# Sample tokens of a retention and sparse-attention layer: state update in one pass, state reads, logits and values in column groups

**Trace summary.** One profiled execution on the slowest core, in us unless ns is written; L12 is line 12 of the kernel. 1 busy time (PEld: TensorE's weight loads), 2 busy tenths in 40 slices (PEclk: granted clock), 3 DMA queues, 4 the chain that ended last, 5 costly groups with the idle time before them and its releaser, 6 DMA issues.

```text
span 1281.8 us, 21857 instructions
## 1 busy us (share of the span) xinstructions
PE 1210.8 (94%) x9169; PEld 1138.5 (89%) x9169; DVE 609.0 (48%) x1174; ACT 447.6 (35%) x765; POOL 580.3 (45%) x255
## 2 busy tenths in 40 slices
PE   2799999998999999999999999999999998999995
PEld 2799997454999999999999989999999997999995
DVE  6400003898995995899995214334251416001013
ACT  5132224765133433334323324242424242223232
POOL 3455556141233342233526485556556355354450
PEclk8899999999999999999999999999999997999998
DMA  5234435174133222222432334534352422622313
GB/s 198 67 99 131 131 110 179 69 268 138 59 107 99 66 67 91 77 67 71 110 103 66 101 91 131 137 91 132 102 153 64 134 67 76 241 70 95 98 33 133
DMA packets 152769, 138.56 MB, mean 108 GB/s; under 512 B 4584, under 2 KB 144984, under 8 KB 151000
## 3 DMA queue, kind: packets, MB, share of 16 engines
q1 hardware_dynamic: 144976, 110.97, 28.8%
q0 software_dynamic: 6976, 22.03, 5.3%
q10 hardware_dynamic: 736, 4.39, 0.9%
HBM read 127.01 MB, written 10.34 MB: 107 GB/s over the span
## 4 chain that ended last, share of the span: by engine, by line
PE 78%; DVE 8%; POOL 5%; DMA 3%; issue 3%; ACT 2%; DVEq 0%; ACTq 0%; POOLq 0%
PE bank L1315 23%; PE bank L1316 22%; PE bank L1317 22%; PE bank L1333 4%; DMA kx<-in_cache_kidx,pidx 3%; DVE bm L996 2%; POOL Wl L777 1%; PE bank L1480 1%; PE bank L1498 1%; POOL rowf L825 1%; PE bank L1640 1%; DVE cand L1062 1%; DVE top L1058 1%; DVE besti L1060 1%; PE bank L1526 1%
## 5 line engine op out<-in xcount | busy, mean ns | idle before, releaser
L1315 PE MATMUL bank<-Hh,Wh 128*128 128x260 f32 (+1 forms) x2496 | 734.1, 294 | 17.7 <-POOL Hl L871 5.6
L1316 PE MATMUL bank<-Hl,Wh 128*128 128x260 f32 (+1 forms) x2496 | 724.8, 290 | 0.0
L1317 PE MATMUL bank<-Hh,Wl 128*128 128x260 f32 (+1 forms) x2496 | 723.9, 290 | 0.0
L777 POOL TENSOR_TENSOR Wl<-Wraw,Wh 128x2048 fp32r<-128x2048 f32 x84 | 386.3, 4599 | 497.4 <-ACT Wh L461 497.0
L1315 PEld LDWEIGHTS bank<-Hh,Wh 128*128 128x128 f32 x2496 | 474.5, 190 | 30.0 <-issue 12.7
L1316 PEld LDWEIGHTS bank<-Hl,Wh 128*128 128x128 f32 x2496 | 474.9, 190 | 1.9 <-issue 1.9
L1317 PEld LDWEIGHTS bank<-Hh,Wl 128*128 128x128 f32 x2496 | 475.1, 190 | 0.0
L461 ACT ACTIVATE Wh<-Wraw 128x2048 fp32r<-128x2048 f32 (+1 forms) x86 | 162.6, 1892 | 393.2 <-PE bank L1317 393.0
L1257 DVE TENSOR_TENSOR Y<-Y,bank 128x512 f32 (+1 forms) x16 | 10.4, 684 | 164.3 <-PE bank L1333 164.3
L980 DVE COPY QS<-mix 128x128 f32<-128x128 f32 x1 | 0.3, 275 | 153.5 <-ACT mix L467 153.5
L1194 DVE TENSOR_TENSOR vx<-bank,eye 8x1024 f32<-8x1024 f32 x8 | 9.7, 1212 | 99.1 <-PE bank L1333 99.0
(11 more groups left out here) (219 smaller groups left out, 1208.6 us busy)
## 6 DMA issues: line engine op xcount, KB each, us to landing
Wraw<-in_w_in SPq DMA_DIRECT2D x36, 1024.0 KB, 5.2
Wraw<-in_w_in SPq DMA_DIRECT2D x64, 512.0 KB, 5.1
Wraw<-in_w_out SPq DMA_DIRECT2D x16, 1024.0 KB, 5.5
XT<-in_x_prompt ACTq DMA_DIRECT2D x4, 1024.0 KB, 8.5
sp__96<-in_state_ret SPq DMA_DIRECT2D x8, 512.0 KB, 4.1
out<-sp__96 SPq DMA_DIRECT2D x8, 512.0 KB, 5.1
Y<-in_x_prompt SPq DMA_DIRECT2D x1, 4096.0 KB
out<-Y SPq DMA_DIRECT2D x4, 1024.0 KB
```

Of the source, the lines that this page charges most:

```text
L777: nc.gpsimd.tensor_tensor(Wl[:, a, :, :], Wraw[:, a, :, :], Wh[:, a, :, :].bitcast(F32), ALU.subtract).then_inc(w_lo, 1)
L1315: mm(bank[i][:, 0:w], wh, Hh[:, kk, s], start=(a == 0 and k == 0), stop=False)
L1316: mm(bank[i][:, 0:w], wh, Hl[:, kk, s], start=False, stop=False)
L1317: last = mm(bank[i][:, 0:w], wl, Hh[:, kk, s], start=False, stop=(a == 1 and k == KC - 1))
```

**Starting point.**

| what | value |
|---|---|
| median of 3 runs | 1285.46 us (1284.99 to 1287.97) |
| profiled execution | 1283.6 us, span 1281.8 us |
| mean granted TensorE clock | 0.978 |
| TensorE busy | 1210.8 us (94%), 9169 matmuls |
| VectorE, ScalarE, GpSimd busy | 609.0, 447.6, 580.3 us |
| chain that ended last, by engine | PE 78%, DVE 8%, POOL 5%, DMA 3%, issue 3%, ACT 2% |

**Reference program.**

```
# retention, 8 heads of 128: the chunk has one token
s_new[h] = exp(log_g[h]) * s_prev[h] + outer(k[h], v[h])        # 128 x 128, an output
o_r[h]   = group_norm(q[h] @ s_new[h])                          # as the reference's inner + cross
# sparse attention: 8 query heads in 2 groups of 4, K and V of 256 selected cache rows
logits = einsum('cgd,kcd->cgk', q, k_g) * 128 ** -0.5
o_a    = einsum('cgk,kcd->cgd', softmax(logits), v_g)
hs = hs + concat(o_r * g_ret * silu(g_r), o_a * silu(g_a)) @ w_out
```

**Patch.** The keys and values of the 8 sample tokens are placed three times in a padded tile of 72 columns (at 0, 32 and 64), transposed, rounded to float32r, and in one of the three groups the rounding error is put in place of the high part. One float32r matmul over 72 rows then makes high times high, high times low and low times high. The state read takes a 32-column window of a zero-padded query as weights and the state as moving operand, with sample tokens 2j and 2j+1 in column group j, so that each head adds into other rows of one accumulated tile `OSn`. Logits and values are laid out in the same way, one column group for each pair of token and key head; softmax runs over 128 rows instead of 16, values accumulate in `SVn`, and the gates of all sample tokens are applied in head 7. The tables `ptb`, `QB` and `sidf` move to other places.

```diff
# ScalarE
                             if half:
+                                nc.scalar.activation(pads[:, 1, :]...[:, 0:9:4, :], bank[i][:, HALF - NS:HALF]..., ACT.Copy).then_inc(vp_done, 1)
                             ins = nc.scalar.activation(vT[:, s], src, ACT.Copy)
...
-                act.wait_ge(ros_mm, h + 1)
-                nc.scalar.activation(OS[:, h, :], bank[5][:, 0:NS], ACT.Copy).then_inc(os_ev, 1)
...
-                nc.scalar.activation(kns[:, :], bank[5][0:NS, 0:P], ACT.Copy, scale=SCALE).then_inc(kn_ev, 1)
+                nc.scalar.activation(kst[:, :], bank[5][0:G3, 0:P], ACT.Copy, scale=SCALE)
+                nc.scalar.activation(raws[64:G3, :], bank[5][64:G3, 0:P], ACT.Copy, scale=SCALE).then_inc(kn_ev, 1)
...
                 nc.scalar.activation(vn[:, :, :]..., bank[7][:, :], ACT.Copy).then_inc(vn_ev, 1)
+                act.wait_ge(vn_tr, 2 * h + 2)
+                nc.scalar.activation(vst[:, :], bank[5][0:G3, 0:P], ACT.Copy)
+                nc.scalar.activation(raws[32:40, :], bank[5][32:40, 0:P], ACT.Copy).then_inc(vs_ev, 1)
# GpSimd, in rotary(h, t)
+                if t == 0:
+                    nc.gpsimd.tensor_tensor(pads[:, 0, :]...[:, 0:9:4, :], XS[:, 0, T:NT]..., XW[:, 0, T:NT]..., ALU.add).then_inc(kp_done, 1)
+                else:
+                    nc.gpsimd.tensor_tensor(QZ[:, :, 31:32], XS[:, 1, T:NT]..., XW[:, 1, T:NT]..., ALU.add).then_inc(qz_done, 1)
# VectorE
+            v_.memset(pads[:, :, :], 0.0)
+            v_.memset(QZ[:, :, :], 0.0).then_inc(pads_zero, 1)
             gate(6)
             logits(7)
-            link(v_.memset(QB[:, :], 0.0))
-            v_.tensor_copy(QB..., mix[:, 0:NH, T:NT]...).then_inc(qb_ready, 1)
+            link(v_.memset(QB[:, :, :], 0.0))
+            for j in range(4):
+                ins = v_.tensor_copy(QB[:, 4 * j:4 * j + 4, NG * j:NG * j + NG]..., mix[:, 0:NH, T + 2 * j:T + 2 * j + 2]...)
...
+            def keep_states_out(h):
+                dve.wait_ge(ros_mm, h + 1)
+                if h:
+                    dve.wait_ge(os_ev, h)
+                    v_.tensor_tensor(OSn[:, :], OSn[:, :], bank[5][:, 0:P], ALU.add).then_inc(os_ev, 1)
+                else:
+                    v_.tensor_copy(OSn[:, :], bank[5][:, 0:P]).then_inc(os_ev, 1)
...
-                dve.wait_ge(vn_tr, 2 * h + 2)
+                dve.wait_ge(kn_ev, 2 * h + 2)
+                v_.tensor_tensor(kst[64:G3, :], raws[64:G3, :], kst[64:G3, :].bitcast(F32), ALU.subtract)
+                dve.wait_ge(vs_ev, h + 1)
+                link(v_.tensor_tensor(vst[32:40, :], raws[32:40, :], vst[32:40, :].bitcast(F32), ALU.subtract))
                 dve.wait_ge(rot_done, 2 * h + 2)
-                v_.tensor_tensor(vx[:, :, :], bank[5][0:NS, 0:P]..., eye[:, :]..., ALU.mult).then_inc(vx_ready, 1)
+                dve.wait_ge(kp_done, h + 1)
+                dve.wait_ge(qz_done, h + 1)
+                v_.tensor_tensor(vx[:, :, :], vst[:, :].bitcast(F32)..., eye[:, :]..., ALU.mult).then_inc(vx_ready, 1)
# TensorE, outputs(h)
                 pe.wait_ge(sn_ready, 2 * h + 2)
-                for b in range(NS):
-                    last = mm(bank[5][:, b:b + 1], sp_[:, b, :], kq[:, 1, T + b:T + b + 1], start=True, stop=True)
+                pe.wait_ge(qz_done, h + 1)
+                for r in range(2):
+                    at_ = 31 - (2 * h + r)
+                    for j in range(4):
+                        last = mm(bank[5][32 * j:32 * j + 32, 0:P], QZ[:, 2 * j + r, at_:at_ + 32], sp_[:, 2 * j + r, :],
+                                  start=(r == 0), stop=(r == 1), tile_position=(0, 32 * j))
# sample_logits(j)
-                    last = mm(bank[7][0:16, 0:SELS], QB[:, 80 * j + 16 * m:80 * j + 16 * m + 16],
-                              skT[:, m // 2, SELS * (m % 2):SELS * (m % 2) + SELS], start=(m == 0), stop=(m == 3))
+                    last = mm(bank[7][32 * m:32 * m + 32, 0:SELS], QB[:, 4 * j + m, :],
+                              skT[:, m // 2, SELS * (m % 2):SELS * (m % 2) + SELS], start=True, stop=True,
+                              tile_position=(0, 32 * m))
# sample_value(j)
-                        last = mm(bank[7][:, 32 + NG * m:32 + NG * m + NG], vg[:, 2 * i + half, P * c:P * c + P],
-                                  spT[:, half, NG * m:NG * m + NG], start=(half == 0), stop=(half == 1))
+                        last = mm(bank[7][32 * m:32 * m + 32, SELS:SELS + P], spT[:, half, 32 * m:32 * m + 32],
+                                  vg[:, 2 * i + half, P * c:P * c + P], start=(half == 0), stop=(half == 1),
+                                  tile_position=(0, 32 * m))
# head loop
-                turn(bank[5][0:NS, 0:P], kq[:, 0, T:NT]).then_inc(kn_tr, 1)
+                pe.wait_ge(kp_done, h + 1)
+                turn(bank[5][0:G3, 0:P], pads[:, 0, :]).then_inc(kn_tr, 1)
...
                 if h == HP + 5:
-                    pe.wait_ge(so_mix, 4)
+                    pe.wait_ge(so_acc, 4)
+                    pe.wait_ge(rn_mix, h)
+                    turn(bank[6][:, 0:P], SVn[:, :]).then_inc(so_tr, 1)
...
-                turn(bank[5][0:NS, 0:P], vT[:, T:NT]).then_inc(vn_tr, 1)
+                pe.wait_ge(vp_done, h + 1)
+                turn(bank[5][0:G3, 0:P], pads[:, 1, :]).then_inc(vn_tr, 1)
+                if h == HP + 5:
+                    pe.wait_ge(so_mix, 2)
...
-                    mm(bank[(5, 7)[j]][:, :], kns[:, :], vx[:, 4 * j:4 * j + 4, :]..., start=True, stop=True)
+                    mm(bank[(5, 7)[j]][:, :], kst[:, :], vx[:, 4 * j:4 * j + 4, :]..., start=True, stop=True)
```

More of the change, by code:

```diff
@@ L72 @@
 NLATE = NT - P
+G3 = 72
 def build(nc, x_prompt, x_sample, cache_k, cache_v, cache_kidx, state_ret, page_table, norm_g, w_in,
@@ L97, in build @@
         ctri = sb("ctri", [P, P])
-        eye = sb("eye", [NS, NS])
+        eye = sb("eye", [G3, NS])
         gains_T = sb("gains_T", [P, KT + NH])
@@ L136, in build @@
         gn, o = place("gn", [KT + NH, P], F32, o)
+        ptb, o = place("ptb", [P, NS, PAGES], I32, o)
         scores, o = place("scores", [NS * SEC, SKEY + 4], F32, 0)
@@ L174, in build @@
         skT, o = place("skT", [P, 2, 512], F32, o)
-        sprob, o = place("sprob", [16, SELS], F32, o)
-        spT, o = place("spT", [P, 2, 16], F32, o)
+        sprob, o = place("sprob", [P, SELS], F32, o)
+        spT, o = place("spT", [P, 2, P], F32, o)
         o = max(o, after_kaT)
         XS, _ = place("XS", [P, 2, NT], F32, o)
-        vx, _ = place("vx", [NS, NS, P], F32, o)
+        vx, _ = place("vx", [G3, NS, P], F32R, o)
         XW, o = place("XW", [P, 2, NT], F32, o + 8 * NT)
-        kq, o = place("kq", [P, 2, NT], F32, o)
+        kq, o = place("kq", [P, 2, T], F32, o)
         vT, o = place("vT", [P, NT], F32, o)
@@ L189, in build @@
         sp_, o = place("sp_", [P, NS, P], F32, o)
-        kns, o = place("kns", [NS, P], F32, o)
-        sidf, _ = place("sidf", [NS, SELS], F32, o)
+        QB, o = place("QB", [P, NS * NKV, 32], F32, o)
+        QZ, o = place("QZ", [P, NS, 64], F32, o)
+        kst, o = place("kst", [G3, P], F32R, o)
+        vst, o = place("vst", [G3, P], F32R, o)
+        raws, o = place("raws", [G3, P], F32, o)
+        pads, o = place("pads", [P, 2, G3], F32, o)
+        OSn, o = place("OSn", [P, P], F32, o)
+        SVn, o = place("SVn", [P, P], F32, o)
+        sidf, _ = place("sidf", [NS, SELS], F32, at["bterm"][0])
         van, o = place("van", [P, 5, NKV * P], F32, at["vT"][0])
@@ L240, in build @@
         sl_max = sem("sl_max"); sl_exp = sem("sl_exp"); sp_ready = sem("sp_ready"); spt_tr = sem("spt_tr"); spt_ev = sem("spt_ev")
-        so_mm = sem("so_mm"); so_mix = sem("so_mix"); m_hi = sem("m_hi"); m_lo = sem("m_lo_even"); m_lo2 = sem("m_lo_odd")
+        so_mm = sem("so_mm"); so_acc = sem("so_acc"); so_tr = sem("so_tr"); so_mix = sem("so_mix")
+        pads_zero = sem("pads_zero"); kp_done = sem("k_pad_done"); vp_done = sem("v_pad_done"); qz_done = sem("q_windows_done"); vs_ev = sem("vs_ev"); m_hi = sem("m_hi"); m_lo = sem("m_lo_even"); m_lo2 = sem("m_lo_odd")
         y_res = sem("y_res"); y_tr = sem("y_tr"); y_add = sem("y_add"); y_sq = sem("y_sq"); y_gain = sem("y_gain"); y_rs = sem("y_rs")
@@ L516, in evacuate @@
                                 act.wait_ge(vn_tr, 2 * h)
+                            if half:
+                                nc.scalar.activation(pads[:, 1, :].rearrange("p (g x) -> p g x", x=8)[:, 0:9:4, :],
+                                                     bank[i][:, HALF - NS:HALF].unsqueeze(1).to_broadcast([P, 3, NS]),
+                                                     ACT.Copy).then_inc(vp_done, 1)
                             ins = nc.scalar.activation(vT[:, s], src, ACT.Copy)
@@ L702, in _ @@
                     act.wait_ge(sl_max, h - HP)
-                    nc.scalar.activation(sprob[:, :], sprob[:, :], ACT.Exp, bias=st4[0:16, 33:34],
-                                         accum_out=st4[0:16, 34:35]).then_inc(sl_exp, 1)
```

(119 more changed lines are left out.)

5 lines of the change are left out of this document (1 added, 4 removed).

**Forecast.** TensorE, never idle in the windows read between 775 and 1052 us, was taken as the bound. Savings of 17.3 us, less additions of 1.5, 0.5, 0.5 and 0.5 us, left net 14.3 us: 1271.5 us, range 1265 to 1279.

**After the run.** The edit saved 1.2% of the run time.

| | before | after |
|---|---|---|
| median | 1285.22 us | 1270.14 us |
| range | 1283.89 to 1287.97 us | 1268.79 to 1271.21 us |
| ratio, with its 95% interval | | 0.9883 (0.9869 to 0.9897) |
| profiled execution, span | 1283.6, 1281.8 us | 1270.5, 1268.7 us |

The account below looks back on a forecast made before the run.

Parts of the forecast that it names:

- Four column groups run together: Sample tokens' logits, reads and values: groups overlap, giving about 0.45 us for logits and 0.6 us for reads and values.
- Reads count five times, 5.5 us: State reads in column groups save 1.1 us a head, counted for five heads only.
- Logits and values, 10.0 us: Column groups save 1.4 us a head on logits and 1.1 us on values, four heads each.
- The update's operand is late, so it gives 0.45 us a head and not 1.45: State update, four heads: one pass instead of four, but its later operand leaves a gain of 0.45 us per head.
- its two terms: State update in each head: TensorE waits about 1 us for the operand, then one pass takes about 0.45 us.
- Head 2 costs 0.5 us more, for two small additions on GpSimd: Two small GpSimd additions ahead of the row gathers cost 0.5 us.
- VectorE's new work costs 1.5 us at head 0, and what head 0 saves is lost: New memsets and copies ahead of VectorE's top-k cost 1.5 us; savings on heads 0 and 1 vanish in waits.
- A further 1.0 us at the end: ScalarE's copies ahead of the last weight conversion cost 0.5 us, transposing the values in head 7 another 0.5 us.
- its way to the other side: Groups fail to overlap, the update's longer chain costs 2 us per head over 4 heads: near 1291 us; slower 0.02.

**Why the prediction was right in its result.**

Forecast were 1271.5 us, 14 us less than before; measured were 1270.1 us, 15.1 us less. The main cause is the column groups. TensorE is busy for all of 260 us in heads 3 to 6 of the kernel before (775 to 1035 us), so what its work there loses, the kernel gains; and state reads fell from 1.68 to 0.57 us, logits from 1.83 to 0.57 us and values from 1.68 to 0.57 us. With all three put back and only the one-pass update left, the kernel took 1285.2 us (ratio to before 1.0001, 0.9991 to 1.0012). With the update put back and the groups left, it took 1270.9 us, 0.8 us more than the whole change. So the groups carry the gain. The one-pass update gives 0.5 to 0.7 us in each of heads 3 to 6 and loses part or all of that in head 2: with it alone, heads 4 to 6 took 59.0 or 59.1 us each against 59.7 before, and head 2 took 63.7 us against 60.1.

- **Four column groups run together.** Right. The forecast put logits at 0.45 us and reads and values at 0.6 us, from a row where eight passes of 512 columns took 1.06 us (a pass is one record of the trace); all came to 0.57 us, so the logits were 0.12 us dearer than forecast. The logits show it alone: they are eight passes of 256 columns before and after. The Trainium skill, "TensorE: Matmul & The Clock Gate", in its section on why this matters for your kernels, advises for outputs of few rows to let each land in a column group of its own, so that the matmuls run at the same time. The trace agrees: 16 passes of 128 columns in 0.57 us are 0.036 us apiece, where a pass of 128 columns alone took 0.11 us in this kernel.
- **Reads count five times, 5.5 us.** Right: with the reads alone put back the kernel took 1275.3 us, so they are worth 5.2 us. **Logits and values, 10.0 us.** Right: 9.9 us, as the difference between the kernel with all three put back (1285.2 us) and that with the reads alone (1275.3 us).
- **The update's operand is late, so it gives 0.45 us a head and not 1.45.** Right, though its two terms were off. The operand is the diagonal product, VectorE's product of the values with a diagonal of ones; TensorE cannot start the update before it is there. In heads 1 and 3 to 6 TensorE stood about 0.9 us, then needed 0.73 us and not 0.45 us for the two matmuls; together 1.6 us against 1.91 us. With the chunk behind it, that is 0.5 to 0.6 us a head: from the outputs of one head to those of the next, in heads 4 to 6, it was 55.7 or 55.8 us, and 56.3 us with the update alone put back. The forecast spoke of one pass instead of four; in the trace four became two. With the operand made sooner (the padded values copied first, one copy left out) and every matmul the same, the kernel took 1264.8 us, 5.3 us less; the two profiled executions show 3.4 of these. So the wait is the larger part of what the update still costs.
- **Head 2 costs 0.5 us more, for two small additions on GpSimd.** The additions cost what was forecast: from VectorE's statistics at the start of the head to GpSimd's last conversion of weights it is 41.2 us against 40.7. The step failed in what it put at nothing: the chain of the update meets that conversion. The subtraction of 8x128 elements took 3.76 us in place of 0.28 us, and TensorE went on 2.1 us after its weights were ready. In the kernel before, this place waited for the weights alone, since the diagonal product read from PSUM.
- **VectorE's new work costs 1.5 us at head 0, and what head 0 saves is lost.** Missed. The diagonal product there came 1.0 us later than TensorE's own delay explains, 0.4 us of it for the larger memset and the copies ahead of the top-k and 0.6 us for two subtractions; the padding's memsets, 0.7 us, lay where VectorE next waited for TensorE anyway. From the start of the product to the next chunk it then was 2.01 us and not 3.25, so 1.2 us came back: 0.3 us less in all and not 1.5 more. Head 1 also kept its 1.6 us, which the forecast had written off.
- **A further 1.0 us at the end**, for ScalarE's copies and the transposition of the values. Missed: from head 7's transposes to the end it was 0.5 us less. GpSimd's last conversion did begin later, 3.6 us after the transposes and not 2.9, but to the last wait for GpSimd's work it is 33.8 us in both kernels, and the cost does not show there. The 0.6 us behind it are in the next stretch of the output projection, which took 22.2 us at a mean granted clock of 0.94 against 22.8 us at 0.91.

That the sum came within 1.1 us of the result after about 1270 us is partly luck. Its parts make 14.3 us less; the two traces, from the values' transposes of head 0 on, have 16.8 us less. Against the forecast's terms head 0 is 1.8 us better, head 1 1.6 us and the end 1.5 us, head 2 is 1.8 us worse and heads 3 to 7 are 0.6 us worse (16.7 for 17.3); and in the stages ahead of the heads, which the forecast left out, the trace after is 3.7 us longer. Two of its figures are also not what its terms give: 14.3 us less than 1285.46 us are 1271.2 us, and its way to the other side ends near 1291 us only if the 2 us of longer chain are taken less the 1.45 us that the passes save.

Of the wait in head 2 the Trainium skill, "SBUF — State Buffer", says in its section on the two separate sides that VectorE and GpSimd share a pair of ports as an exclusive lock, which a VectorE operation with two inputs in SBUF needs while GpSimd reads SBUF. The runs agree: as long as both inputs of the subtraction lay in SBUF it took 3.76 us, with one of them in PSUM 0.28 us in the midst of GpSimd's work, and then the product behind it, with two in SBUF, took 5.07 us instead of 1.22 us.

Left open: why the stages ahead of the heads took 3.7 us longer in the profile after. 3.2 us are there at the first attention logits, where TensorE had waited 2.6 us longer for gathered index keys; only one profile of each kernel was compared, and that the moved tables have a part in it was not tested. Nor was the one-pass update tried with a product that stays clear of GpSimd in head 2. An estimate of what that could give: 2.1 us by TensorE's wait there, 1.3 us by comparison with the kernel that has only the update put back, whose head 2 took 61.3 us against 62.6.

**What to carry to other kernels.**

Where TensorE is never idle, count small matmuls by the time that they occupy in the chain, not by their arithmetic: eight matmuls of one column took 1.68 us, and the same product with the small operand as weights in column groups 0.57 us. It is the groups that save here: the logits, eight passes of 256 columns before and after, went from 1.83 to 0.57 us. Fewer passes help only as far as their operand is there: write down the chain that makes the operand (here two copies, a subtraction and a product, behind a third copy) beside the matmuls that hide it. When an operand moves from PSUM to SBUF on VectorE, look for GpSimd work at that time, since an operation that was free of it before can then take as long as GpSimd's.

**What the runs showed of the hardware.**

- A VectorE operation of 0.28 us with both inputs in SBUF took 3.76 us under a GpSimd operation of 4.51 us; the same with one input in PSUM took 0.28 us. An operation on 128x4 elements with a single tensor as input, and a column of scalars, took 3.89 us from 718.33 us, while GpSimd converted from 717.61 to 722.19 us, and so ended 0.03 us after it. So not only operations with two tensors in SBUF are held. The kernel before has this too, 3.9 us from 716.63 us.

```profile
717.61 4.58 POOL L791 TENSOR_TENSOR Wl<-Wraw,Wh 128x2048 fp32r<-128x2048 f32 x1 [9.33 <-ACT Wh L468]
...
718.33 3.89 DVE L1158 TENSOR_SCALAR st<-mv,cols 128x4 f32<-128x4 f32 x1
```

- The three kinds of column-group work cost the same 0.57 us: eight passes of 256 columns or sixteen of 128.
- Two float32r matmuls of 72x512 took 0.73 us behind a wait, and two float32 matmuls of 8x512 took 1.91 us.
